# Two transformer blocks on one core: values of the neighbourhood attention two heads at a time, and the second layer's first values amid the last expert pairs

## What was changed

- The values of two heads (two halves of the partitions of a bank) alternate in every block of keys, instead of one head after the other: in the first block's forgetting attention, in the context attention and in the neighbourhood attention.
- In the neighbourhood attention the values and their two evacuations are made for two jobs at once, at every second job, ahead of the transposes instead of behind them; logits and maxima run one job ahead, and the logits wait for the maximum of two jobs before instead of its exponential.
- Between the first block's layers, the norm of token block 0 is made two quads (of four pairs) earlier, and six units of the next layer's values stand one by one ahead of pairs 248 to 253; two are left behind the pairs. The last pair that TensorE sums no longer stands behind two of them. At the end of the second layer nothing is moved.

```diff
+LEAD, V_EARLY = (4, 2), 6
@@ values of the first block (the context attention likewise)
-                for m in range(2):
-                    h = 2 * (n % 4) + m
-                    for kb in range(b + 1):
+                for kb in range(b + 1):
+                    for m in range(2):
+                        h = 2 * (n % 4) + m
                         last = pe.matmul(bank[4 + J % 2][m * HD:(m + 1) * HD, 0:P], v_tok[:, kb, 512 + h * HD:512 + (h + 1) * HD],
...
@@ tensor
-                pe_v(pe, L, 0, range(2 if L else 0, KD))
+                pe_v(pe, L, 0, range(V_EARLY if L else 0, KD))
...
-                    if p == PAIRS - 4:
+                    if p == PAIRS - 4 * LEAD[L] + 4:
                         pe_transposes(pe, z + 2, 0)
-                    if p < PAIRS - 2:
-                        pe_sum(pe, L, [p])
+                    unit = p - (PAIRS - 2 - V_EARLY)
+                    if L + 1 < DEPTH and 0 <= unit < V_EARLY:
+                        if unit == 0:
+                            pe_normed(pe, z + 2, 0)
+                            pe.wait_ge(c_res, 16)
+                        pe_v(pe, L + 1, 0, [unit])
+                    pe_sum(pe, L, [p])
...
-                if L + 1 < DEPTH:
-                    pe_normed(pe, z + 2, 0)
-                    pe_v(pe, L + 1, 0, range(2))
-                pe_sum(pe, L, range(PAIRS - 2, PAIRS))
@@ scalar, vector
-                    if Q == QUADS - 1:
+                    if Q == QUADS - LEAD[L] + 1:
                         act_norm_evac(act, z + 2, next_gain(L), [0], 2)
...
-                    if Q == QUADS - 2:
+                    if Q == QUADS - LEAD[L]:
                         act_norm_squares(act, z + 2, [0])
...
-                    if Q == QUADS - 2:
+                    if Q == QUADS - LEAD[L]:
                         dve_norm_scale(dve, z + 2, [0])
@@ neighbourhood attention, TensorE
-        def pe_lat_values(pe, J, hh):
-            pe.wait_ge(a_cp, J + 1)
-            pe.wait_ge(a_out, J - 1)
-            half_ = slice(hh % 2 * HD, (hh % 2 + 1) * HD)
+        def pe_lat_values(pe, i):
+            J, hh = JOBS_AB + 2 * i, 2 * i % 8
+            pe.wait_ge(a_cp, J + 2)
+            pe.wait_ge(a_out, J - 2)
             for kb in range(4):
                 vals = lab_v if kb < NB else ctxV
-                last = pe.matmul(bank[4 + J % 2][half_, 0:P], vals[:, kb % NB, hh * HD:(hh + 1) * HD],
-                                 pt[:, J % 2, kb * P:(kb + 1) * P], start=(kb == 0), stop=(kb == 3))
-            last.then_inc(a_pv, 1)
+                for m in range(2):
+                    last = pe.matmul(bank[4 + i % 2][m * HD:(m + 1) * HD, 0:P], vals[:, kb % NB, (hh + m) * HD:(hh + m + 1) * HD],
+                                     pt[:, m, kb * P:(kb + 1) * P], start=(kb == 0), stop=(kb == 3))
+                    if kb == 3:
+                        last.then_inc(a_pv, 1)
...
             for n in range(16 + 2):
-                if n < 16:
-                    J, b, hh = JOBS_AB + n, n // 8, n % 8
-                    if n >= 2:
-                        pe.wait_ge(a_ex, J - 1)
+                for ahead in (range(2) if n == 0 else range(n + 1, min(n + 2, 16))):
+                    J, b, hh = JOBS_AB + ahead, ahead // 8, ahead % 8
+                    if ahead >= 2:
+                        pe.wait_ge(a_mt, J - 1)
...
+                if n >= 3 and n % 2:
+                    pe_lat_values(pe, (n - 3) // 2)
                 if 1 <= n <= 16:
...
                     att_weights_pe(pe, JOBS_AB + n - 1, 4, 6)
-                if n >= 2:
-                    pe_lat_values(pe, JOBS_AB + n - 2, (n - 2) % 8)
@@ neighbourhood attention, VectorE (ScalarE evacuates two jobs at once in the same way)
             for n in range(18):
+                for ahead in (range(2) if n == 0 else range(n + 1, min(n + 2, 16))):
+                    att_biased_max(dve, JOBS_AB + ahead, 1, 2 * S, na_bias[:, ahead, :])
                 if n < 16:
-                    att_biased_max(dve, JOBS_AB + n, 1, 2 * S, na_bias[:, n, :])
                     att_weights(dve, JOBS_AB + n, 1, 2 * S)
...
```

More of the change, by code:

```diff
@@ L721, in pe_ab @@
                     pe.wait_ge(a_out, J - 1)
-                    for m in range(2):
-                        hh = 2 * (n % 4) + m
-                        for kb in range(2):
+                    for kb in range(2):
+                        for m in range(2):
+                            hh = 2 * (n % 4) + m
                             last = pe.matmul(bank[4 + J % 2][m * HD:(m + 1) * HD, 0:P], ctxV[:, kb, hh * HD:(hh + 1) * HD],
@@ L1226, in scalar @@
                             next(steps, None)
-                    if Q == QUADS - 2:
+                    if Q == QUADS - LEAD[L]:
                         act_norm_squares(act, z + 2, [0])
                         act.activation(stat[:, 0, 12:13], half[:, 2:3], ACT.Gelu)
+                    if Q == QUADS - 2:
                         if L + 1 < DEPTH:
@@ L2031, in act_lat_ab @@
                     att_copy(act, JOBS_AB + n - 1, 4, 6)
[L2032 to L2036, removed]
+                if n >= 3 and n % 2:
+                    i = (n - 3) // 2
+                    toks = slice(i // 4 * P, (i // 4 + 1) * P)
+                    act.wait_ge(a_pv, JOBS_AB + 2 * i + 2)
+                    act.activation(hr1[:, i % 4, toks], bank[4 + i % 2][:, 0:P], ACT.Copy).then_inc(a_or, 1)
             for g in range(6):
@@ L2058, in dve_lat_ab @@
             for n in range(18):
+                for ahead in (range(2) if n == 0 else range(n + 1, min(n + 2, 16))):
+                    att_biased_max(dve, JOBS_AB + ahead, 1, 2 * S, na_bias[:, ahead, :])
                 if n < 16:
-                    att_biased_max(dve, JOBS_AB + n, 1, 2 * S, na_bias[:, n, :])
                     att_weights(dve, JOBS_AB + n, 1, 2 * S)
[L2062 to L2067, removed]
+                if n >= 3 and n % 2:
+                    i = (n - 3) // 2
+                    toks = slice(i // 4 * P, (i // 4 + 1) * P)
+                    dve.wait_ge(a_or, i + 1)
+                    dve.tensor_tensor(hl1[:, i % 4, toks], bank[4 + i % 2][:, 0:P], hr1[:, i % 4, toks],
+                                      ALU.subtract).then_inc(a_out, 2)
             for g in range(4):
@@ L2280, in dve_mla @@
                     h = (n - 5) // 2
-                    dve.wait_ge(a_or, 16 + h + 1)
+                    dve.wait_ge(a_or, 8 + h + 1)
                     dve.tensor_tensor(hl1[:, h, 0:S], bank[7][:, 0:S], hr1[:, h, 0:S], ALU.subtract).then_inc(m_lo, 1)
```

## What the kernel has to compute

```python
# first block, one layer
h = rms_norm(x, norm1_g[layer]); proj = h @ w_in[layer]       # dv, fv are columns of it: the "values"
...                                                           # forgetting attention: 8 heads of 64
x = x + peer_ffn(rms_norm(x, norm2_g[layer]), ...)            # 128 experts a token, u dot and v sum

# second block, neighbourhood attention, 8 heads of 64, per block of 128 queries
p = softmax(concat([q @ k_window.T * scale + bias, q @ k_ctx.T * scale]))   # 256 + 256 keys
o = p[:, :256] @ v_window + p[:, 256:] @ v_ctx
```

## Where the time went without the edit

| what | value |
|---|---|
| median of 3 runs | 3216.46 us (3216.05 to 3218.63) |
| time of the profiled execution, its span | 3219.09 us, 3217.3 us |
| granted TensorE clock, mean share | 0.959 |
| TensorE busy (matmul) | 2966.5 us, 92% |
| VectorE busy | 2338.0 us, 73% |
| ScalarE busy | 1261.5 us, 39% |
| DMA moved | 1003.50 MB, mean 312 GB/s |
| values of the first block's layers (L504), last of them | start at 1097.3 us |
| values of the neighbourhood attention (L1953) | 2419.8 to 2458.3 us |

### One profiled run, no edit

How to read it: one execution, slowest core, us unless ns; L and a number is a source line. 1 busy time by engine, 2 the same in 40 slices (tenths; PEclk the granted TensorE clock), 3 DMA queues, 4 the chain that set the end, 5 groups by cost and what they waited for, 6 DMA issues and landing times. The chain is left out here.

```text
span 3217.3 us, 43385 instructions
## 1 busy us (share of the span) xinstructions
PE 2966.5 (92%) x15700; PEld 2384.2 (74%) x15700; DVE 2338.0 (73%) x4668; ACT 1261.5 (39%) x2941; POOL 694.6 (22%) x701
## 2 busy tenths in 40 slices
PE   8999899997778899989998899959999999999998
PEld 5877577673445587757766676739997999997898
DVE  5776776778876776687777877777754787856564
ACT  2423423233353342342322322255455544445544
POOL 1103333334433111233333332330000010000000
PEclk9999999997888899999999999979999999999999
DMA  9659999999998877999999999977761786852453
GB/s 358 223 197 401 389 418 418 418 418 415 396 370 345 318 246 276 365 411 418 418 418 418 411 418 418 418 309 231 229 227 41 250 284 231 273 170 66 159 183 105
DMA packets 202771, 1003.50 MB, mean 312 GB/s; under 512 B 23760, under 2 KB 24560, under 8 KB 136768
## 3 DMA queue, kind: packets, MB, share of 16 engines
q0 software_dynamic: 99968, 635.81, 49.3%
q1 hardware_dynamic: 100944, 361.15, 31.3%
q10 hardware_dynamic: 1648, 3.78, 0.3%
HBM read 999.57 MB, written 1.05 MB: 311 GB/s over the span
## 5 line engine op out<-in xcount | busy, mean ns | idle before, releaser
L340 PE MATMUL bank<-hT,ring 128*128 128x256 f32 x3744 | 842.6, 381 | 0.0
L340 PEld LDWEIGHTS bank<-hT,ring 128*128 128x128 f32 x3744 | 716.1, 192 | 156.5 <-issue 62.6
L1437 DVE CUSTOM_DVE_ANT_0 gring<-gring,t_tok 128x1024 f32<-128x1024 f32 x402 | 490.4, 1222 | 270.0 <-DMA gring<-in_expert_uv,idx 266.2
L467 POOL DMA_INDIRECT gring<-in_expert_uv,idx x402 | 471.7, 1173 | 903.6 <-PE bank L637 571.3
L637 PE MATMUL bank<-gring,dg 128*128 128x512 f32 x792 | 422.5, 663 | 110.1 <-ACT dg L964 110.0
L1782 DVE TENSOR_TENSOR wl<-ring,wr 128x1024 fp32r<-128x1024 f32 x309 | 377.3, 1223 | 193.9 <-ACT wr L1777 193.8
L954 ACT ACTIVATE gel<-pre 128x1 f32<-128x1 f32 x512 | 103.3, 202 | 901.9 <-DVE pre L1437 898.5
L1777 ACT ACTIVATE wr<-ring 128x1024 fp32r<-128x1024 f32 x309 | 324.6, 1056 | 315.4 <-PE bank L1788 292.5
L1786 PE MATMUL bank<-hr,wr 128*128 128x258 f32 (+1 forms) x1512 | 430.0, 284 | 0.8 <-DVE hT L1767 0.6
L1788 PE MATMUL bank<-hr,wl 128*128 128x258 f32 (+1 forms) x1512 | 426.6, 282 | 0.0
L1787 PE MATMUL bank<-hl,wr 128*128 128x258 f32 (+1 forms) x1512 | 426.5, 282 | 0.0
(11 more groups left out here) (345 smaller groups left out, 4270.8 us busy)
## 6 DMA issues: line engine op xcount, KB each, us to landing
ring<-in_stream SPq DMA_DIRECT2D x679, 512.0 KB
lat_ada<-in_ada POOLq DMA_DIRECT2D x66, 512.0 KB, 5.3
t_tok<-in_ada POOLq DMA_DIRECT2D x56, 512.0 KB, 5.2
gring<-in_ada POOLq DMA_DIRECT2D x56, 512.0 KB, 6.0
gring<-in_expert_uv,idx POOLq DMA_INDIRECT x402
na_bias_sb<-in_na_bias POOLq DMA_DIRECT2D x1, 4096.0 KB, 14.5
x<-in_x SPq DMA_DIRECT2D x2, 512.0 KB, 4.3
gs<-in_cond ACTq DMA_DIRECT2D x2, 512.0 KB, 7.8
```

The source lines that it names most:

```text
L340: last = pe.matmul(out, w[:, k * P:(k + 1) * P], act_T[:, k, :], start=(k == 0), stop=(k == KD - 1))
L467: pool.indirect_dma_start(out=pair_at(L, place_), out_offset=None, in_=io[f"expert_uv{L}"], in_offset=bass.IndirectOffsetOnAxis(ap=idx[:, ...
L1437: dve.tensor_tensor_reduce(out=rows, in0=rows, in1=t_tok[:, p // SLOTS, :], scale=1.0, scalar=0.0, op0=ALU.mult, op1=ALU.add, accum_out=pr ...
```

## Measured

Change in run time: -0.33%.

| | before | after |
|---|---|---|
| median | 3216.63 us (9 runs, 3215.42 to 3219.82) | 3207.21 us (9 runs, 3203.17 to 3210.54) |
| ratio | | 0.9967, 95% interval 0.9957 to 0.9977 |
| profiled execution, its span | 3219.09 us, 3217.3 us | 3203.17 us, 3201.4 us |

The medians differ by 9.4 us and the ratio says 10.6 us. The two profiled spans differ by 15.9 us, since the profile of after caught its fastest run: at the first of the first layer's 256 dots (VectorE's products with the gathered rows u) it is 1.5 us behind the profile before, and at the 209th 2.8 us ahead, though up to there only the order of the attention values has changed.

The account below looks back on a forecast made before the run. TensorE's program order was taken to bound all three places that matter. Gains of 7 us between the layers, 3 in the neighbourhood attention and 2 in the forgetting attention summed to 12 us: 3204.5 us predicted, range 3198 to 3212.

Parts of the forecast that it names:

- the 7 us: Between the layers: transposes for token block 1 gain 6.3 us, the norm comes about 1 us forward; about 7 us expected.
- ScalarE's squares for the norm: Between the layers: the last sum no longer stands behind two units, bringing the norm forward by about 1 us.
- all of it would last: Between the layers: following work hangs on these transposes on both engines, so about 7 us should last.
- 3 us were predicted: Neighbourhood attention: alternating saves up to 8 us over 16 jobs; about 3 us remain after TensorE's waits at jobs without values.
- TensorE for full: Neighbourhood attention: TensorE is full, the values of a job holding it 1.01 us.
- the overlap of the two halves: Neighbourhood attention: halves overlap, so alternating heads saves up to half of 1.01 us in each of 16 jobs, 8 us.
- the new limit at jobs without values: Neighbourhood attention: TensorE waits for transposes, the next maximum (0.69 us), then weights, before transposing again; about 3 us remain.
- 2 us were predicted: Forgetting attention: TensorE is full; four jobs per layer with two blocks of keys gain about 0.25 us each, 2 us.
- alternating heads would save about half of the values' time: Forgetting attention: from four records taking 0.65 us on one half, 0.44 on both; about 0.25 us gained per two-block job.
- The way to the slower side: Whole kernel: non-overlapping halves and early units holding up sums that free gather buffers, ending near 3224 us; slower 0.04.
- The context attention, put at nothing: Context attention: it lies under the gathers, so the change gains nothing there.

## Review

### Why the prediction was right in its sum, and wrong in its terms

The kernel gained 9.4 us by its medians (10.6 by the ratio) where 12 us were predicted, and 3207.21 us lies inside the range. Two causes make the gain, and each was measured alone. The earlier norm and the six early units between the layers gave 5.5 us (ratio 0.9983, 0.9974 to 0.9992), and the neighbourhood attention gave 6.4 us (0.9980, 0.9971 to 0.9989). The terms of the sum were 7, 3 and 2 us. They were sized wrongly in both directions, and that the sum came so near is in part luck.

**Between the layers: the mechanism was right, the 7 us were too many.** The prediction said that six units of values, 10.46 us, held up transposes whose input had long been ready, and that leaving two units would bring the transposes about 7 us forward. Counted from the last dot (VectorE's last product with a gathered row), they came 7.5 us forward, from 16.49 to 9.03 us, and ScalarE's squares for the norm came 1.2 us forward, as forecast. The step that failed is that all of it would last. At the second layer's first logits 5.8 us were left (66.10 to 60.27 us behind the last dot). Those logits wait for VectorE, which works through the modulation products after its part of the norm: TensorE waited for it 2.67 us before and 1.54 us after. VectorE's first product came 6.5 us forward, and 0.7 us of that went again into waits for the weights that the products read, which are loaded by DMA (1.6 us of such waits before, 2.3 us after).

**What TensorE lost to its clock was free in the whole change, but not with this part alone.** In the whole change the transposes and the 32 values behind TensorE's idle time took 2.8 us longer than before (1.97 and 15.80 us against 1.04 and 13.97 us), with a granted clock of 0.50 at the transposes. That looks like the missing part of the 7 us, and it is not: with four early units instead of six, TensorE had little idle time, the clock stayed at 1.00 and the values took 13.97 us, but the first logits came only 0.13 us sooner. VectorE is ready for the logits' last step 59.8 to 59.9 us after the last dot in either kernel, and TensorE was done with what that step needs after 56.0 us with four units and 58.7 us with six. With the part between the layers alone TensorE lost 4.8 us from the transposes on, was done after 60.8 us, and VectorE waited for it 0.97 us: there the first logits came 4.9 us forward instead of 5.8.

**The neighbourhood attention: 3 us were predicted, the stage gave 5.3 us.** It takes 40.2 us instead of 45.5. The prediction took TensorE for full and put all the gain down to the overlap of the two halves (the values of two heads lie on the two halves of a bank's partitions). The values of two heads at once do take 1.03 us instead of twice 1.01 us, and the new limit at jobs without values is where it was expected: transposes, maximum, weights, transposes, 2.25 us, 1.07 us of which VectorE spends waiting for the transposes. The overlap was sized about right: on top of logits and maxima that run ahead it is worth 2.4 us. The step that failed is that TensorE was full, which put the running ahead at nothing. With logits and maxima run ahead and the values untouched, the stage already fell to 42.6 us, by 2.9 us. Before, VectorE had stood idle 0.88 us in each job for ScalarE's exponential, and its weights came a little late for TensorE's transposes (a job took 2.64 us, and 2.51 us then). The busy share hid this: from 2419.8 to 2450.8 us of the kernel before, TensorE's matmul rows cover 30.99 of 31.00 us, since a row of the values lasts 0.27 us while the next one begins about 0.12 us after it, so that a wait of this size leaves no gap.

**The forgetting attention: 2 us were predicted, nothing came.** The step that failed is that alternating heads would save about half of the values' time. Eight matmul records on two halves took 0.66 us before and after, and the jobs followed each other after 5.55 and 5.54 us. With only four records for each head, the second head had run beside the first already. That alternating matters for longer sequences was shown in the neighbourhood attention: with eight records for each head and the heads one after the other, a pair took 1.51 us, against 1.03 us alternating. Four records on one half against four on both (0.65 and 0.44 us) had shown that halves overlap; they had not shown that the old order kept them from it.

The Trainium skill, page "TensorEngine Tiling (Array Packing)", section "Key Properties", says that different tiles can execute weight loads and matmuls in parallel. The traces agree for the two halves: 16 records in 1.03 us instead of twice 1.01 us.

**The way to the slower side did not come.** Halves that don't overlap, and early units that hold up the gathers, were the two conditions. The halves overlap. With the part between the layers alone, the last of the first layer's 256 dots came 2.7 us later than in the kernel before, but the 209th dot, ahead of all the moved units, was 3.0 us behind already, so no delay can be put down to the units. The context attention, put at nothing, was not measured alone.

### What to carry to other kernels

Before counting on an overlap, look at whether the old order has it already: compare in the trace what the same number of records takes on one half and on both, and reorder only where a stream is longer than the lead that the second one is seen to have (four records here). Follow a gain on one engine to the next place where two engines meet; what the slower one needs there decides how much lasts. A clock lost on the other engine costs only what exceeds its lead there: nothing in the whole change, 0.97 us with the part between the layers alone. A stage that looks full can still wait a little for every job: compare the distance between the same two steps from job to job (0.97 and 1.14 us here from logits to transposes) and not busy time.

### What the runs showed of the hardware

- Matmuls on the two halves of the columns (128*64 each) run side by side, and a matmul on one half can start while earlier ones on the other are still to run. With eight records for each half in program order one after the other, four of each ran together (1.51 us), the second half's first record starting with the first half's fifth; with four for each half, all did (0.66 us for eight, 0.65 us for four on one half); alternating, all did (1.03 us for sixteen).
- After a stretch with no matmul (1068.5 to 1071.8 us) TensorE's granted clock stood at 0.50 (1.2 GHz) until 1078 us, with transposes at 1.97 us instead of 1.04 us. With the part between the layers alone and 4.97 us idle, it was 0.50 from 1077.8 to 1084 us, and the transposes took 1.97 us again. In the kernel with four early units, with values running until about 1071.3 us and 1.55 us idle ahead of the transposes, it stayed at 1.00 (2.4 GHz).
